# Expert products of a mixture-of-experts layer on one core: the next pair's gate and up products issued ahead of this pair's down products

## The diff under test

One function per pair becomes two. `pair_products(p)` holds the gate and up products of pair p and the row transposes of pair p+1; `pair_down(p)` holds the activation transposes and down products of pair p. TensorE now runs `pair_products(p + 1)` ahead of `pair_down(p)`. A wait on `gu_act` is added so that the PSUM bank of pair p-2 is free before the products of pair p write it. The other engines keep their programs.

```diff
-            def pair(p, par, slot, turn, wturn, first=False, last=False):
-
+            def pair_products(p, first=False):
+
+                par, slot, wturn = p % 2, 2 * (p % 3), p // 3
                 for i in range(2):
                     pe.wait_ge(ld_gu[slot + i], 32 * wturn + 32)
                 pe.wait_ge(xt_read, p + 1)
+                if p >= 2:
+                    pe.wait_ge(gu_act, p - 1)
 
                 if first:
                     gate_or_up(0, par, slot, 2 + par).then_inc(pe_gate0, 1)
...
-                if not last:
-                    pair_gathered(p + 1, 1 - par, turn + par)
+                pair_gathered(p + 1, 1 - par, p // 2 + par)
+
+            def pair_down(p, first=False):
+
+                par, slot, wturn = p % 2, 2 * (p % 3), p // 3
                 pe.wait_ge(gu_act, p + 1)
                 hidden(par).then_inc(pe_aT, 1)
                 pe.wait_ge(aT_read, p + 1)
...
             keep_going(6, 2)
+            pair_products(0, first=True)
             for p in range(PAIRS - 1):
-                pair(p, p % 2, 2 * (p % 3), p // 2, p // 3, first=(p == 0))
+                if p + 1 < PAIRS - 1:
+                    pair_products(p + 1)
+                pair_down(p, first=(p == 0))
```

## The computation

```python
def hier_moe(h, rgw, rgb, rew, reb, wg, wu, wd):
    hf = h.reshape(B * T, D)
    # ... top-1 group, top-2 experts inside it: combine (tokens x 32 experts)
    a = jax.nn.silu(jnp.einsum('nd,edf->nef', hf, wg)) * jnp.einsum('nd,edf->nef', hf, wu)
    y = jnp.einsum('nef,efd->nd', a * combine[:, :, None].astype(a.dtype), wd)
    return y.reshape(B, T, D)
```

## The kernel as it stood

| | us |
|---|---|
| median of three runs | 1154.08 |
| profiled execution | 1151.47 |
| its span | 1149.6 |
| TensorE busy | 1075.7 (94%) |
| VectorE busy | 579.9 (50%) |
| ScalarE busy | 403.9 (35%) |
| GpSimd busy | 101.1 (9%) |

### Profiler output for the unedited kernel

One profiled execution on the slowest core, in us unless ns is written; L12 is line 12 of the kernel. 1 busy time (PEld: TensorE's weight loads), 2 busy tenths in 40 slices (PEclk: granted clock), 3 DMA queues, 4 the chain that ended last, 5 costly groups with the idle time before them and its releaser, 6 DMA issues.

```text
span 1149.6 us, 14128 instructions
## 1 busy us (share of the span) xinstructions
PE 1075.7 (94%) x5605; PEld 781.0 (68%) x5605; DVE 579.9 (50%) x884; ACT 403.9 (35%) x795; POOL 101.1 (9%) x108
## 2 busy tenths in 40 slices
PE   3999999999999999999999999999999999888785
PEld 2678768888887787777887777788888433323332
DVE  4488715856545454542445665655648422212127
ACT  5342222222245566552227666441332111101104
POOL 1000011221000000000000101000021111111102
PEclk9999999999999999999999999999999999998998
DMA  9856743321432312314222211483629999999985
GB/s 306 272 184 227 240 171 101 101 65 56 160 106 72 103 56 64 120 55 138 74 83 64 62 65 46 177 342 148 250 82 359 399 421 420 419 420 420 421 360 239
DMA packets 71410, 226.17 MB, mean 197 GB/s; under 512 B 9389, under 2 KB 19942, under 8 KB 56882
## 3 DMA queue, kind: packets, MB, share of 16 engines
q1 hardware_dynamic: 64098, 209.40, 48.9%
q0 software_dynamic: 4464, 10.12, 2.3%
q10 hardware_dynamic: 2784, 5.77, 1.5%
HBM read 205.68 MB, written 25.72 MB: 201 GB/s over the span
## 4 chain that ended last, share of the span: by engine, by line
PE 74%; DVE 9%; ACT 8%; issue 5%; DMA 3%; SPq 1%; ACTq 0%; DVEq 0%
PE ps L1127 40%; PE ps L1375 9%; PE ps L1395 5%; PE ps L1287 3%; DMA arena<-in_w_ada 2%; PE ps L1320 2%; ACT arena L1716 2%; DVE arena L1938 2%; PE ps L1304 2%; ACT w_high L1531 2%; PE ps L1081 2%; PE ps L1158 1%; PE ps L1382 1%; PE ps L1172 1%; PE ps L1368 1%
## 5 line engine op out<-in xcount | busy, mean ns | idle before, releaser
L1127 PE MATMUL ps<-w_high,h_high 128*128 128x512 f32 x600 | 239.8, 400 | 0.5 <-ACT o_whole L1578 0.4
L1127 PE MATMUL ps<-w_high,h_low 128*128 128x512 f32 x600 | 234.1, 390 | 0.0
L1127 PE MATMUL ps<-w_low,h_high 128*128 128x512 f32 x600 | 233.7, 389 | 0.0
L1883 DVE TENSOR_TENSOR w_low<-w_loaded,w_high 128x2048 fp32r<-128x2048 f32 x44 | 101.3, 2303 | 110.9 <-ACT w_high L1531 110.9
L1127 PEld LDWEIGHTS ps<-w_high,h_high 128*128 128x128 f32 x600 | 112.9, 188 | 27.6 <-issue 4.2
L1127 PEld LDWEIGHTS ps<-w_high,h_low 128*128 128x128 f32 x600 | 112.6, 188 | 24.3
L1127 PEld LDWEIGHTS ps<-w_low,h_high 128*128 128x128 f32 x600 | 112.8, 188 | 22.1
L1375 PE MATMUL ps<-arena 128*64 128x512 f32 x448 | 104.9, 623 | 12.9 <-issue 12.9
L1531 ACT CAST w_high<-w_loaded 128x2048 fp32r<-128x2048 f32 x44 | 84.0, 1908 | 63.5 <-DMA w_loaded<-in_w_in 41.8
L1375 PEld LDWEIGHTS ps<-arena 128*64 128x64 f32 x448 | 35.5, 143 | 81.0 <-issue 81.0
L1639 ACT COPY arena<-ps 128x512 f32<-128x512 f32 x55 | 32.3, 586 | 154.2 <-PE ps L1127 153.7
(11 more groups left out here) (305 smaller groups left out, 1660.7 us busy)
## 6 DMA issues: line engine op xcount, KB each, us to landing
arena<-in_moe_w_gate SPq DMA_DIRECT2D x32, 1024.0 KB, 23.2
arena<-in_moe_w_up SPq DMA_DIRECT2D x32, 1024.0 KB, 25.3
arena<-in_moe_w_down SPq DMA_DIRECT2D x32, 1024.0 KB, 26.1
w_loaded<-in_w_in SPq DMA_DIRECT2D x27, 1024.0 KB, 6.1
arena<-in_w_ada SPq DMA_DIRECT2D x24, 1024.0 KB, 6.3
w_loaded<-in_w_in ACTq DMA_DIRECT2D x5, 1024.0 KB, 5.6
y_rows<-arena SPq DMA_DIRECT2D x10, 512.0 KB, 7.0
gates<-arena SPq DMA_DIRECT2D x20, 256.0 KB, 2.0
```

The costliest lines, as they stand in the source:

```text
L1127: mm = pe.matmul(out, x[:, t, kk * P:(kk + 1) * P], w[w_buf(i)][:, k, :], start=(begins and k == 0 and j == 0), stop=(k == HK - 1 and j == ...
L1883: dve.tensor_tensor(w_lo[b][:], w_raw[b], w_hi[b][:].bitcast(F32), ALU.subtract).then_inc(w_split, 1)
```

## Measured

Change in run time: +7.7%.

The changed kernel takes 1241.95 us, median of four runs (1238.88 to 1245.86), against 1154.12 before: a ratio of 1.0768 with a 95% interval of 1.0747 to 1.079. The forecast was 1228, between 1200 and 1245.

What follows compares the result with a forecast made beforehand. A loop through scaling, scatter, gather, transposes and down products bounds the pairs: 8.5 us later start, thirteen loops 248, then about 7, so 59 us more, 1213; with 13 to 26 for slowed TensorE, 1228 us, range 1200 to 1245.

Steps and rivals of the forecast that it cites:

- the direction: Whole kernel: slower with chance 0.95, the same 0.02, faster 0.03.
- the closed loop: In each pair, scaling, scatter, gather, transposes and down products wait on one another in a circle, about 19.1 us.
- The removed wait: TensorE's short wait on the activation goes away, about 0.65 us in each pair.
- The wait for the gather: Row transposes after the next products wait 6.6 us a pair for a gather landing about 10.4 us after issue.
- The length of the loop: Per pair: 2.8 scaling and scatter, 10.4 gather, 2.7 less 0.65 transposes, 3.65 down products, 0.2 to VectorE: about 19.1 us.
- the allowance: Transposes and down products behind the gather: one or two us a pair for TensorE slowed by pauses, 13 to 26 us.
- The ends: Outside the thirteen loops: first down products about 8.5 us later, the fifteenth about 7 us after the last loop.
- The last gap: After thirteen loops, the fifteenth down products follow by about 7 us through scaling and activation, with nothing left leading.
- The time: Whole kernel: 1228 us, range 1200 to 1245; 1213 before the slowing of TensorE by pauses.
- The way to the other side: Pairs: gathers land in about 4.1 us, weights follow a faster TensorE, 14 pairs save 0.65 us each: 1145 us.
- The rival that fell: Experiments' rival for the pairs: down weights' slots come free later, so weights come late; time stays about 1240 us; no chance given.

## Looking back

### Why the kernel became slower, and where the prediction held

**The main cause: the row gather came onto the path that sets the end.** GpSimd issues the gather of a pair behind the scatter of the pair three earlier, which waits for that pair's scaled down products. In the new order TensorE wants those rows right after the very next products, ahead of the next down products. So each pair's down products wait, through scaling, scatter, gather and transposes, for the down products of the pair before. The profile shows 13 waits of the row transposes for gathers, 90.9 us together, and twelve turns of this loop take 22.0 us each where a pair took 14.6 before. With the gather issued ahead of that scatter, and nothing else touched, the kernel took 1167.04 us instead of 1241.95. With the row transposes alone put back behind the down products it took 1164.13. With GpSimd's order left alone but only an eighth of the weight bytes loaded from expert 6 on, the gather landed in 4.5 us instead of 11.1 and a turn took 13.0: most of what makes the loop long is a gather that lands beside the full weight stream.

**Point by point.** The prediction of the direction and of the closed loop held.

- *The removed wait.* The prediction put TensorE's wait on the activation at 0.65 us a pair. That fits the kernel before, 9.1 us in 14 waits, and it did go, but for one wait of 2.5 us.
- *The wait for the gather.* It put 6.6 us a pair from a gather of 10.4 us; measured were 7.0 (90.9 over 13), with a median landing of 11.1 us.
- *The length of the loop.* It summed 19.1 us and allowed one or two more for TensorE's clock, which it guessed from one slow set of products; twelve loops measured 22.0 each. Its 2.8 us for scaling and scatter run from the start of the scaling and not, as it said, from the end of the down products; the 0.2 us between them stand in the sum apart, so the sum is not touched. Two terms were too small. The gather took 11.2 us on average from its issue to the transposes, not 10.4. From the transposes to the next scaling it was 7.9 us, not the 5.9 summed without the clock. With 30 matmuls of no use put into each wait, which held the clock at 1.00, that stretch took 5.6 us and the loops 20.1, although the gather came a little later there, 11.6 us. So the lower clock costs about 2 us a turn, the top of the allowance. The thirteenth loop took only 16.4 us: the weight loads were ending, and its gather landed in 6.6 us.
- *The ends.* The first down products were put 8.5 us later and came 8.7 later. The last gap was put at about 7 us and took 8.7, as its down products also ran at the lower clock (5.35 us instead of 3.65).
- *The time.* 1228 was forecast, from 1200 to 1245; 1241.95 came, near the top. The forecast took 15 of its 13 to 26 us for the clock, which needed the whole allowance, and the gather was 0.8 us longer in each loop; the short thirteenth loop gave 2.7 us back.
- *The way to the other side.* The strongest way to a faster kernel, 1145 us, needed gathers of about 4 us and a weight stream that follows a faster TensorE. The gathers were not quick, and the second condition fails even with the gather off the path: when it was issued ahead of the scatter, the DMA engines ran at 420 GB/s, as in the kernel before, the gate and up products waited 26.1 us, for weights as far as can be read, and the time was 1.25% above the kernel before and not 1145 us. So apart from the loop the new order costs about 14 us, where this way had it saving about 9.

**The rival that fell.** The DMA rate in the pairs fell from 420 to 323 GB/s, which looks as if weights were asked for too late. The kernel with the gather ahead of the scatter and the one with the row transposes put back ask for the down weights behind the next products as well, and lost only about 14 and 11 us; over the pairs both moved 420 GB/s again. So the idle DMA is for the most part the result of the loop and not its cause.

**What stays open.** How the remaining 14 us of the kernel with the gather moved ahead divide was read from its trace, not tested: the DMA engines stand nearly idle for about 6 us, as the first down weights are asked for 10 us later, and the down products of the last two full pairs now both stand between the last full products and the last pair's.

### What to carry to other kernels

Before work is moved ahead in one engine's order, follow each of its inputs back to the instruction that requests it, on whatever engine that is, and ask what that request stands behind: here GpSimd's program order tied a prefetch to the end of an older pair, and moving the consumer by one step closed a loop. A transfer's price is its landing time beside the traffic that it will meet, here 11.1 us and not 4.5. Idle time can also have a price in the clock of what follows: here waits of about 7 us cost about 2 us more each. Removing a wait of 0.65 us a pair did not pay here even without the loop: the two kernels that did so were still about 11 and 14 us slower than before.

### What the runs showed of the hardware that was not expected

- The same indirect gather landed in 11.1 us (median) beside the full weight loads and in 4.5 us beside loads of an eighth of the bytes.
- The eight row transposes of a pair took 1.97 us at a granted clock of 0.50, behind waits of 5.8 to 8.3 us, and 1.16 us at 1.00, behind filler work.
- Matmuls of no use, put into a wait of about 7 us, raised the granted clock between 925 and 1105 us from 0.80 to 1.00 and made the kernel about 20 us faster (1222.21 against 1241.95 us); twice as many made it 59 us slower.
